# Expert passes of a mixture of experts: 32 experts in nine passes, ranked on the chip by token count

**Profile.** How to read it: one execution, slowest core, us unless ns; L and a number is a source line. 1 busy time by engine, 2 the same in 40 slices (tenths; PEclk the granted TensorE clock), 3 DMA queues, 4 the chain that set the end, 5 groups by cost and what they waited for, 6 DMA issues and landing times.

```text
span 1060.4 us, 10671 instructions
## 1 busy us (share of the span) xinstructions
PE 849.2 (80%) x4050; PEld 456.8 (43%) x4050; DVE 389.6 (37%) x1008; ACT 158.0 (15%) x245; POOL 166.0 (16%) x331
## 2 busy tenths in 40 slices
PE   4987999959999998999987595758577595767783
PEld 2653666526656665674554141313223141312421
DVE  4548886577857411111552121202112121202203
ACT  2121114343244110000320000000000000000101
POOL 1386855316611200000000000000000000000000
PEclk9988998879989999999989787879788797978877
DMA  9522231341213224148389999999999999999411
GB/s 272 181 80 79 80 120 30 120 138 41 80 52 118 79 80 165 63 122 331 149 355 431 427 426 430 426 426 428 428 428 427 428 428 428 427 428 410 192 72 49
DMA packets 68137, 261.75 MB, mean 247 GB/s; under 512 B 13444, under 2 KB 31480, under 8 KB 56952
## 3 DMA queue, kind: packets, MB, share of 16 engines
q1 hardware_dynamic: 51880, 253.04, 59.3%
q10 hardware_dynamic: 16208, 8.05, 2.7%
HBM read 254.90 MB, written 6.18 MB: 246 GB/s over the span
## 4 chain that ended last, share of the span: by engine, by line
PE 55%; DMA 33%; DVE 6%; SPq 2%; issue 2%; ACT 2%; POOL 0%; DVEq 0%; ACTq 0%; PEldq 0%
PE bank L559 25%; DMA arena<-in_w_exp_down_dram 12%; DMA arena<-in_w_exp_gate_dram 11%; DMA arena<-in_w_exp_up_dram 9%; PE bank L796 7%; PE bank L673 3%; PE bank L813 2%; PE bank L552 2%; PE bank L641 2%; PE bank L866 2%; PE bank L574 1%; PE bank L623 1%; PE bank L584 1%; SPq L473 1%; PE bank L585 1%
## 5 line engine op out<-in xcount | busy, mean ns | idle before, releaser
L559 PE MATMUL bank<-arena 128*128 128x320 f32 x960 | 284.1, 456 | 7.5 <-DMA arena<-in_w_branch_a_dram 4.5
L796 PE MATMUL bank<-arena 128*32 128x512 f32 x1024 | 144.7, 729 | 116.6 <-DMA arena<-in_w_exp_gate_dram 75.8
L559 PEld LDWEIGHTS bank<-arena 128*128 128x128 f32 x960 | 189.9, 201 | 98.8 <-issue 27.3
L796 PEld LDWEIGHTS bank<-arena 128*32 128x32 f32 x1024 | 39.3, 130 | 215.8 <-issue 214.0
L1790 DVE TENSOR_TENSOR arena<-bank,arena 128x512 f32<-128x512 f32 (+1 forms) x54 | 37.3, 690 | 238.0 <-PE bank L779 237.1
L813 PE MATMUL bank<-arena 128*32 128x512 f32 x512 | 66.5, 677 | 14.8 <-DMA arena<-in_w_exp_down_dram 14.1
L766 PE MATMUL bank<-arena 128*128 128x128 f32 (+3 forms) x384 | 71.6, 319 | 4.1 <-DVE arena L1765 4.1
L766 PEld LDWEIGHTS bank<-arena 128*128 128x128 f32 (+1 forms) x384 | 56.6, 202 | 24.4 <-issue 5.9
L1830 DVE TENSOR_TENSOR arena<-bank,arena 128x512 f32<-128x512 f32 x8 | 8.5, 1058 | 100.3 <-issue 93.8
L813 PEld LDWEIGHTS bank<-arena 128*32 128x32 f32 x512 | 20.6, 122 | 55.4 <-issue 48.2
L779 PE MATMUL bank<-arena 128*128 128x512 f32 (+1 forms) x108 | 42.4, 609 | 2.1 <-ACT arena L1174 1.1
(11 more groups left out here) (351 smaller groups left out, 932.5 us busy)
## 6 DMA issues: line engine op xcount, KB each, us to landing
arena<-in_w_exp_gate_dram SPq DMA_DIRECT2D x33, 2048.0 KB, 22.7
arena<-in_w_exp_up_dram SPq DMA_DIRECT2D x33, 2048.0 KB, 22.0
arena<-in_w_exp_down_dram SPq DMA_DIRECT2D x33, 2048.0 KB, 20.2
arena<-in_w_in_dram SPq DMA_DIRECT2D x13, 2048.0 KB, 8.9
out_hg_s_dram<-arena ACTq DMA_DIRECT2D x8, 512.0 KB, 3.2
arena<-in_w_glu_dram SPq DMA_DIRECT2D x2, 2048.0 KB, 7.9
arena<-in_w_branch_a_dram SPq DMA_DIRECT2D x2, 2048.0 KB, 8.9
arena<-in_w_out_dram SPq DMA_DIRECT2D x2, 2048.0 KB, 8.9
```

Source lines behind the costliest of these rows:

```text
L559: last = mm(bank(st, NT), w[:, k, j * P:(j + 1) * P], act[:, k, :], start=k == 0, stop=k == kt - 1)
L796: last = mm(ps[b][e * CAP:(e + 1) * CAP, :], xT[:, k, e * CAP:(e + 1) * CAP], w, start=k == 0, stop=k == KD - 1)
```

**Timings so far.**

- median of 3 runs: 1062.8 us
- profiled execution: 1062.09 us, span 1060.4 us, granted TensorE clock 0.882
- PE busy: 849.2 us, 80% of the span
- DVE busy: 389.6 us, 37%
- ACT busy: 158.0 us, 15%
- loads of gate, up and down weights: 33 each, 2048 KB each
- chain of work that ended last: PE 55%, DMA 33%, DVE 6%

**Reference program.**

```python
def hier_moe(h, w_rg, b_rg, w_re, b_re, w_gate, w_up, w_down):
    B, L, D = h.shape                       # 256 prompt tokens, 64 sample tokens, D = 1024
    t = h.reshape(B * L, D)
    g_logits = (t @ w_rg + b_rg).astype(jnp.float32)
    g_prob = jax.nn.softmax(g_logits, axis=-1)
    g_idx = jnp.argmax(g_logits, axis=-1)
    ...
    top_v, top_i = lax.top_k(e_logits, MOE_TOP_K)      # top 2 of the 8 experts of one group
    top_w = jax.nn.softmax(top_v, axis=-1) * g_w[:, None]
    expert_id = g_idx[:, None] * MOE_EXPERTS_PER_GROUP + top_i
    combine = jnp.einsum('tk,tke->te', top_w, jax.nn.one_hot(expert_id, N_EXPERTS, dtype=jnp.float32))
    y = jnp.zeros((B * L, D), jnp.float32)
    for e in range(N_EXPERTS):                         # 32 experts, each 1024 -> 512 -> 1024
        hid = jax.nn.silu(t @ w_gate[e]) * (t @ w_up[e])
        y = y + combine[:, e:e + 1] * (hid @ w_down[e])
    return y.reshape(B, L, D)

h = h + mix                                            # token mixer: HGRN2 and S5 branches
h = h + hier_moe(rmsnorm(h, norm_ffn_g[l]), ...)
y = rmsnorm(h, norm_final_g)
```

**Patch.** There are now nine passes. The first holds experts 0 to 3 as before, with loads at fixed addresses. The other 28 experts are ranked by their token counts. The four largest of them get two column groups each (64 columns), and each is in one of the last four passes, with two single experts beside it: three experts and nine loads in such a pass, where the others have four and twelve. The second to fifth passes hold four single experts. `by_size` computes the ranks, `relocate` moves every token's slot number to the new order, and `expert_ids` writes the expert number of each rank; the queue that issues the loads waits for them (`ids_ready`) ahead of the second pass, reads three or four indices in each pass, and addresses its loads by them. The loop for further tiles stays, for what is over 64 tokens in those four experts and over 32 in all others, the four fixed ones included; its weights may now be loaded before the last shares are added. The down loads of the last pass are four slots in three transfers each.

```diff
-NQ = NE // QUAD
+FIXED = QUAD
+PAIRED = 4
+GROUPS = [[0, 1, 2, 3]] * ((NE - PAIRED * 3) // QUAD) + [[0, 0, 1, 2]] * PAIRED
+NEXP = [g[-1] + 1 for g in GROUPS]
+NQ = len(GROUPS)
...
-CHUNKS = 3 * QUAD
-OV_SLOT = [RING[(CHUNKS * NQ + n) % RN] for n in range(3)]
+NCHUNK = [3 * n for n in NEXP[:-1]] + [2 * NEXP[-1] + KE]
+FIRST = [sum(NCHUNK[:q]) for q in range(NQ + 1)]
+OV_SLOT = [(RING[n % RN], n // RN) for n in range(FIRST[NQ], FIRST[NQ] + 3)]
...
-def in_pieces(q, c):
-
-    return q == 0 and c < 2 * QUAD or q == NQ - 1 and c >= 2 * QUAD
+def in_parts(q, stage):
+
+    return (q, stage) in ((0, 0), (0, 1), (NQ - 1, 2))
+
+
+def by_count(q, i):
+
+    n = q - (NQ - PAIRED)
+    return PAIRED * i + n if n >= 0 else 3 * PAIRED + QUAD * (q - 1) + i
...
             for q in range(NQ):
-                for c in range(CHUNKS):
-                    s, turn = chunk_slot(q, c)
-                    src, e = (wg_d, wu_d, wd_d)[c // QUAD], c % QUAD
-                    sp.wait_ge(used[s], USED[s] + turn)
-                    if in_pieces(q, c):
-
-                        sp.dma_start(ring[s].rearrange("p (e n) -> p e n", e=QUAD),
-                                     src[QUAD * q:QUAD * (q + 1)].rearrange("e (p k) n -> p e (k n)", p=P)[
-                                         :, :, D * e:D * (e + 1)]
-                                     ).then_inc(full[s], 16)
-                    else:
-                        sp.dma_start(ring[s], src[QUAD * q + e].rearrange("(p k) n -> p (k n)", p=P)).then_inc(full[s], 16)
+                if q == 1:
+                    sp.wait_ge(S["ids_ready"], 1)
+                if q:
+                    ex = [sp.value_load(ids[0:1, by_count(q, i):by_count(q, i) + 1], min_val=0, max_val=NE - 1)
+                          for i in range(NEXP[q])]
+                for stage, src in enumerate((wg_d, wu_d, wd_d)):
+                    parts = in_parts(q, stage)
+                    for i in range(KE if parts else NEXP[q]):
+                        s, turn = chunk_slot(q, stage * NEXP[q] + i)
+                        sp.wait_ge(used[s], USED[s] + turn)
+                        if q == 0 and parts:
+                            sp.dma_start(ring[s].rearrange("p (e n) -> p e n", e=QUAD),
+                                         src[0:FIXED].rearrange("e (p k) n -> p e (k n)", p=P)[:, :, D * i:D * (i + 1)]
+                                         ).then_inc(full[s], 16)
+                        elif q == 0:
+                            sp.dma_start(ring[s], src[i].rearrange("(p k) n -> p (k n)", p=P)).then_inc(full[s], 16)
+                        elif not parts:
+                            sp.dma_start(ring[s], src[bass.ds(ex[i], 1), :, :].rearrange(
+                                "o (p k) n -> p (o k n)", p=P)).then_inc(full[s], 16)
+                        else:
+                            for e in range(NEXP[q]):
+                                sp.dma_start(ring[s][:, D * e:D * (e + 1)], src[bass.ds(ex[e], 1), :, :].rearrange(
+                                    "o (p k) n -> p (o k n)", p=P)[:, D * i:D * (i + 1)]).then_inc(full[s], 16)
 
...
             with sp.If(n_ov > 0):
-                for s in OV_SLOT:
-                    sp.wait_ge(used[s], USED[s] + CHUNKS * NQ // RN)
+                for s, turn in OV_SLOT:
+                    sp.wait_ge(used[s], USED[s] + turn)
...
+            def gate_up(q, stage):
+
+                b, first, parts = 2 + stage, stage * NEXP[q], in_parts(q, stage)
+                slots = [] if parts else [landed(q, first + i) for i in range(NEXP[q])]
                 for k in range(KD):
-                    if not whole and k % 2 == 0:
+                    if parts and k % 2 == 0:
                         piece = landed(q, first + k // 2)
-                    for e in range(QUAD):
-                        w = ring[slots[e]][:, DE * k:DE * (k + 1)] if whole else \
-                            ring[piece][:, D * e + DE * (k % 2):D * e + DE * (k % 2 + 1)]
-                        last = mm(ps[b][e * CAP:(e + 1) * CAP, :], xT[:, k, e * CAP:(e + 1) * CAP], w,
+                    for g, i in enumerate(GROUPS[q]):
+                        w = ring[piece][:, D * i + DE * (k % 2):D * i + DE * (k % 2 + 1)] if parts else \
+                            ring[slots[i]][:, DE * k:DE * (k + 1)]
+                        last = mm(ps[b][g * CAP:(g + 1) * CAP, :], xT[:, k, g * CAP:(g + 1) * CAP], w,
                                   start=k == 0, stop=k == KD - 1)
-                        if whole and k == KD - 1:
-                            last.then_inc(used[slots[e]], 1)
-                    if not whole and k % 2:
+                        if not parts and k == KD - 1 and i not in GROUPS[q][g + 1:]:
+                            last.then_inc(used[slots[i]], 1)
+                    if parts and k % 2:
                         last.then_inc(used[piece], 1)
 
...
+            pe.sem_inc(S["ov_dn"], 1)
             for q in range(NQ):
...
                 pe.wait_ge(S["added"], 6 * NQ)
-                pe.sem_inc(S["ov_dn"], 1)
                 with pe.Fori(0, n_ov) as j:
...
+            def by_size():
+
+                link(STT(key, nE, float(NE), iota32, ALU.mult, ALU.subtract))
+                link(TS(key[:, 0:FIXED], iota_s[:, 0:FIXED], -1.0, -float(NE), ALU.mult, ALU.add))
+                link(TT(cmp_, key.unsqueeze(1).broadcast_to([P, NE, NE]), bt(key, NE), ALU.is_gt))
+                link(RED(rnk.unsqueeze(2), cmp_, X, ALU.add))
+
+            def relocate():
+
+                three = lambda v: v.unsqueeze(1).broadcast_to([P, 3, NE])
+                TS(paired, rnk, float(PAIRED), None, ALU.is_lt)
+                link(TS(tpos, rnk, float(QUAD), float(QUAD * (NQ - PAIRED)), ALU.mult, ALU.add))
+                for at, step in ((PAIRED, 2 - QUAD * PAIRED), (2 * PAIRED, 1 - QUAD * PAIRED), (NE - FIXED, -(NE - 3 * PAIRED))):
...
+            def expert_ids():
+
+                row = cmp_[0:1]
+                link(TT(row, rnk[0:1].unsqueeze(1).broadcast_to([1, NE, NE]), bt(iota32[0:1], NE), ALU.is_equal))
+                link(TT(row, row, iota32[0:1].unsqueeze(1).broadcast_to([1, NE, NE]), ALU.mult))
+                link(RED(key[0:1].unsqueeze(2), row, X, ALU.add))
+                link(v_.tensor_copy(ids[0:1], key[0:1]))
+                dve.sem_inc(S["ids_ready"], 1)
+
+            def overflow():
...
             in_order = lambda v, rows: v[0:rows, :].rearrange("p (c k) -> p k c", k=KE)
+            by_size()
             for q in range(NQ):
 
                 dve.wait_ge(S["sel_done"], q + 1)
                 copy_xT(P).then_inc(S["xT_done"], 1)
                 if q == 0:
-                    spread()
+                    relocate()
                 if q + 1 < NQ:
                     build_pass(q + 1)
                 if q == 0:
-                    overflow()
+                    expert_ids()
+                    spread()
                 if q:
...
                 weighted_pass(q)
+                if q == 0:
+                    overflow()
             add_shares(NQ - 1)
```

More of the change, by code:

```diff
@@ L172, in chunk_slot @@
 def chunk_slot(q, c):
-    n = CHUNKS * q + c
+    n = FIRST[q] + c
     return RING[n % RN], n // RN
-def in_pieces(q, c):
-    return q == 0 and c < 2 * QUAD or q == NQ - 1 and c >= 2 * QUAD
+def in_parts(q, stage):
[3 more added lines that the diff above has]
+    return PAIRED * i + n if n >= 0 else 3 * PAIRED + QUAD * (q - 1) + i
 def mixer_moe(nc, a, o):
@@ L291, in mixer_moe @@
         fixk = part(155.25, 3 * NE, "p (t e) -> p t e", t=3)
-        fix = part(155.625, 6, "p (k t) -> p k t", k=2)
         tiles = part(155.75, OV)
@@ L295, in mixer_moe @@
         base32 = part(158.5, NE)
+        key, rnk, tpos, lin, paired = (part(153.625 + 0.25 * i, NE) for i in range(5))
+        cap_e, base_e = part(155.125, NE), part(155.875, NE)
+        ids = part(156, NE).bitcast(I32)
+        cmp_ = part(108, NE * NE, "p (e f) -> p e f", e=NE)
         ident = sb("ident", [P, P])
@@ L347, in mixer_moe @@
                  "pick_done", "xT_done", "sel_done", "on_done", "f_done", "q_done", "fin_sum",
-                 "fin_done", "y_out", "dve", "pool", "act", "ov_w", "ov_ss", "ov_p",
+                 "fin_done", "y_out", "dve", "pool", "act", "ov_w", "ov_ss", "ov_p", "ids_ready",
                  "ov_g", "ov_u", "ov_dn",
@@ L482, in _ @@
                     ex = sp.value_load(ovi[0:1, bass.ds(j, 1)], min_val=0, max_val=NE - 1)
-                    for s, src in zip(OV_SLOT, (wg_d, wu_d, wd_d)):
+                    for (s, turn), src in zip(OV_SLOT, (wg_d, wu_d, wd_d)):
                         sp.dma_start(ring[s], src[bass.ds(ex, 1), :, :].rearrange(
@@ L779, in share, with landed @@
                 return mm(ps[b][r:r + n, :], wpT[:, t0:t0 + n], yrow[:, c % 2, :], start=True, stop=True)
-            def landed(q, c):
+            def landed(q, c, transfers=1):
                 s, turn = chunk_slot(q, c)
```

(83 more changed lines are left out.)

**Forecast.** The prediction took the passes to be bound by weight loads, with the overflow tile serial behind them. 1062.8 - 54.3 (tile) + 4 (last pass) + 1.5 (three-expert passes) + 1 (ranking) = 1015 us, range 1004 to 1028 us.

**After the run.** Change in run time: -5.1%.

The changed kernel took 1007.74 us (median of 4 runs, 1003.7 to 1008.46) against 1062.25 us before (median of 4, 1058.02 to 1062.9). The ratio is 0.9488, with a 95% interval of 0.9466 to 0.9511: 54.5 us less. The profiled execution took 1007.23 us, with a span of 1005.2 us and a mean granted clock of 0.909 (before 1060.4 us and 0.882). The prediction was 1015 us, 1004 to 1028 us.

The account below looks back on a forecast made before the run.

Parts of the forecast that it names:

- the tile of the overflow loop: Behind the last shares: without its load and matmuls, squares end at 995.6 us, not 1049.9 us; 54.3 us gone.
- a bet at 7 in 8: Condition of the 54.3 us: the one expert over 32 tokens is among the 28 ranked; fixed: 1 in 8.
- put off: Before the final norm: only the overflow loop's tile had delayed the last square, which ended at 1049.9 us.
- 4 us for the last pass: Last pass: 31.8 us of TensorE against 29.4 us for six loads, plus 2 us of hand-offs; about 4 us late.
- 1.5 us for the three-expert passes: Sum's term for the last four passes, from an allowance of 0 to 4 us; loads and TensorE nearly even.
- 1 us for the ranking: First pass: at most some 18 us of vector instructions, mostly covered by twelve loads; 0 to 3 us.
- their end at 985 us: End of all passes: bound by weight loads, the 96 loads are kept, so the end stays at about 985 us.
- The step that missed: Three-expert passes: 41.5 us of TensorE plus 2 us of hand-offs against 44.1 us of loads; 0 to 4 us.
- the 0.6 us of the prediction: Spare time in a three-expert pass: 44.1 us of loads against 41.5 us of TensorE and 2 us of hand-offs.
- The rival: Large expert is a fixed one, its tile still runs, three-expert passes become TensorE-bound: about 1075 us; slower 0.08.
- the tile's earlier load: In the overflow loop, should the tile still run: its weights load earlier, which saves some 4 us.

**Why the prediction was right, and which of its terms were not.**

**The tile was the gain.** The prediction said that the tile of the overflow loop is what stands between the last shares and the final norm, and that it and the squares behind it, 54.3 us, go if the large expert is one of the ranked ones. That held. That this expert has no more than 64 tokens showed in the kernel before, which ran a single tile for it; that it is a ranked one lies in the input and was a bet at 7 in 8, so that much was luck. The main cause of the measured 54.5 us is that this tile no longer runs: a second load of one expert's weights, 48 matmuls on them and the shares, one after another, with only the selection of its tokens beside the load, and then the squares of all rows over again (the prediction took them for put off; they had been taken once already). The final norm starts at 995.14 us in place of 1050.28 us. With only the loop's trip count set to zero in the kernel before, it took 1006.7 us, though it then leaves out the tokens over 32; with the whole change in, but the four largest experts held at 32 tokens and the tile's load released late, 1061.66 us. So the extra 32 columns for the largest expert carry the gain, and the ninth pass, the ranking and the indexed loads carry none of it. The forecast of 1015 us was 7.3 us too high, and 6.5 us of that are what it set aside for costs: 4 us for the last pass, 1.5 us for the three-expert passes and 1 us for the ranking.

**The passes did not get longer in sum.** The prediction kept their end at 985 us since 96 loads of 4.9 us stay 96 loads. The last down piece was multiplied from 984.29 us (before 984.75 us), and in full passes loads addressed by an index ran at 427 to 428 GB/s, as the fixed ones had. The Trainium skill's "DMA: Bandwidth & Descriptors" (section "Where 436 GB/s comes from") gives a ceiling of 435 GB/s for the ports into SBUF, and says that for transfers between HBM and SBUF the HBM side, at about 358 GB/s, is what binds. Here the measurement decides: the loads at 427 to 428 GB/s stayed within 2% of the first figure, in agreement with it, and ran well over the second.

**The step that missed: TensorE's work was priced at the wrong clock.** The prediction took the 41.5 us that a four-expert pass kept TensorE busy, added 2 us of hand-offs, set 43.5 us against the 44.1 us of nine loads, and allowed 0 to 4 us over four passes (1.5 us in its sum); for the last pass it took 31.8 us of work against 29.4 us, and allowed 4 us. Of these 5.5 us the kernel paid some 0.8 us by the two profiles: from the gate stage of the second pass to the last down piece it took 394.99 us (589.30 to 984.29 us), and before 394.24 us (590.51 to 984.75 us). The busy times had been measured at granted clocks of 0.85 and 0.81, in passes in which TensorE stopped ahead of each stage, for 12.12, 5.08 and 1.92 us in the one, and for 10.2, 5.4 and 1.3 us in the last. TensorE in the first of them (start us, us, operation, idle time before and what ended it):

```profile
886.22 9.85 PE L796 MATMUL bank<-arena 128*32 128x512 f32 x64 [12.12 <-DMA arena<-in_w_exp_gate_dram]
...
905.79 8.61 PE L796 MATMUL bank<-arena 128*32 128x512 f32 x64 [5.08 <-DMA arena<-in_w_exp_up_dram]
...
925.36 8.77 PE L813 MATMUL bank<-arena 128*32 128x512 f32 x64 [1.92 <-DMA arena<-in_w_exp_down_dram]
```

Each stage began behind its stop at the lower of TensorE's two levels (1.2 against 2.4 GHz): in the gate stage of the last pass before, each group of four matmuls took 0.80 to 0.86 us for about the first six groups, and then 0.43 us. With three loads to a stage the stops ahead of up shrink to 0.0 to 0.3 us and those ahead of down to 0.7 us, the granted clock of the pass rises to 0.93, up and down take 7.07 us each where they took 8.61 and 8.77 us, and a pass keeps TensorE busy for 38.3 us. In the last pass the work was 26.2 us instead of 31.8 us, and TensorE stood 1.36 us waiting for the last down piece instead of running late. That pass still lasted 31.1 us and not 29.4 us; where the 1.7 us come from was not tested. The Trainium skill's "TensorE: Matmul & The Clock Gate" (section "Part 1: The HAM clock gate") says that the clock passed to the array follows how busy it has lately been; the trace agrees, with 0.85, 0.93 and 1.00 granted to passes in which TensorE stopped for less and less.

What a three-expert pass really had to spare was measured by filling it with further transposes on TensorE. With 6.9 us more of TensorE in each of the first three three-expert passes the kernel took 1008.06 us, the same; with 13.8 us more it took 1023.99 us. In that run a pass lasts 49.8 us, 13.8 us of them the added work: a pass without any stop for a load needs 36.0 us, hand-offs in it, and not 43.5 us. That puts the spare time at 8.1 us, and not at the 0.6 us of the prediction: 4.9 us of idle time, 2.8 us by which the gate stage shrinks (9.87 to 7.07 us) when nothing stops ahead of it, and some tenths more at the other stages.

**The ranking was hidden.** The prediction allowed 1 us, of 0 to 3, for at most 18 us of vector instructions. Those of 1024 elements took 1.21 to 1.23 us (estimated at 1.3 us), and from 538 to 566 us VectorE was busy for 22.91 us, against 13.03 us before: 9.9 us more. The queue that issues the loads did wait 6.0 us for the indices, and issued the second pass's first load at 560.85 us in place of 554.30 us, but the four down loads ahead of it were still landing. The waits of the DMA queue (us in total, times, longest), and then its timeline with the last loads of the first pass and the first of the second, both of the changed kernel:

```profile
SPq L479 <- DVEq L1804: 6.0, 1, 6.0
```

```profile
546.28 5.48 SPq L491 DMA_DIRECT2D arena<-in_w_exp_down_dram  x4
560.85 1.95 SPq L493 DMA_DIRECT2D arena<-in_w_exp_gate_dram  x4
```

Four loads of 4.9 us are 19.6 us of transfers, issued from 546.28 us on, so a load issued at 560.85 us still finds the engines at work. The second pass's gate stage began at 589.30 us (before 590.51 us), 45.0 us behind the first pass's (before 46.7 us); why the first pass is shorter was not looked into, but a cost of the ranking does not show in it. With the tile alone gone from the old order the time was 1.0 us less than with the whole change by the medians, and 1.8 us more by the ratios to the kernel before in each series: what ranking and ninth pass cost is within the noise.

**The rival.** The way to a slower kernel, the large expert among the four with fixed places, needed the tile to run again. It did not: no load beyond the 96 was issued. Its price was too high as well. It set 3 us on each three-expert pass and 4 us on the last, and took off 4 us for the tile's earlier load. With nine passes and the tile running the kernel took 1057.07 us, not 1075 us: the three-expert passes are not bound by TensorE, while the earlier load was worth 4.6 us, much as forecast (1061.66 us with the load released late). That kernel's tile belongs to a ranked expert; one of a fixed expert was not run.

**What to carry to other kernels.**

Serial work behind the last full stage is worth its whole length: where one item over a capacity starts a tile of its own, room for it in a pass whose length is set by loads is nearly free, even if that pass is a ninth one. This holds as long as the item fits: a fixed expert over 32 tokens, or a ranked one over its room, would bring the tile back. Before a busy time of TensorE is set against a new, shorter stage, look at the granted clock it was measured at and at the stops ahead of it: such a time holds work at the low clock that goes away as the stops do. Spare time in a pass is best measured by filling it, since the idle time alone (4.9 us here) is less than what can be filled (8.1 us).

**What the runs showed of the hardware.**

Four matmul streams side by side on column groups of 32 took the time of one: in the run with nine passes and the tile in the loop, the tile's 16 down matmuls of 128x512 on one group took 7.07 us, and the 64 of a down stage on four groups took 7.07 us as well. And a vector instruction on one partition was hardly cheaper than on 128: 1.21 us for 1x1024, 1.23 us for 128x1024, in the timeline of the changed kernel:

```profile
539.97 1.23 DVE L1760 TENSOR_TENSOR arena<-arena 128x1024 f32<-128x1024 f32 x1
...
553.81 1.21 DVE L1800 TENSOR_TENSOR arena<-arena,iota_s 1x1024 f32<-1x1024 f32 x1
```
